# Hybrid stick-breaking and sparse attention block: two row blocks taken into the folds, six raw buffers, an output projection in units

## The chip, the cores and the metric

One Trainium2 chip, all eight cores, one program. The 1024 tokens are dealt out in turn: core c owns the queries c, c + 8, c + 16, ..., 128 of them, and computes their rows of the output. What all tokens share (keys and values of the sparse heads, the indexer's keys) each core computes for itself. The metric is the device time of the slowest core in microseconds, the median over several executions.

## The reference

```python
h = rmsnorm(x, norm_g)                       # x (1024, 2048) float32
proj = h @ w_in                              # sb_q, sb_k, sb_v, sb_gate, dq, dk, dv, dsa_gate, iq, ik, iw
# group A, 8 stick-breaking heads of 128, strictly causal
z = q @ k.T * scale
log_beta, log_1m_beta = log_sigmoid(z), log_sigmoid(-z)        # masked
w = exp(log_beta + reverse_cumsum(log_1m_beta) - log_1m_beta)
o_sb = head_rmsnorm(w @ v, sb_out_g) * silu(sb_gate)
# group B, 8 sparse heads, 2 kv heads, partial rotary
rel = relu(q_idx @ k_idx.T * idx_scale)      # 16 index heads of 64
sel = top_k(sum_i rel_i * w_idx_i, 256)      # causal, per query
o_dsa = head_rmsnorm(softmax(q @ k[sel].T * scale) @ v[sel], dsa_out_g) * silu(dsa_gate)
x = x + concat(o_sb, o_dsa) @ w_out
return rmsnorm(x, final_g)
```

## The kernel before

Every large product is a float32 product made of three matmuls on rounded parts: `hi*hi + hi*lo + lo*hi`. ScalarE makes the `hi` part (a copy to float32r) and VectorE the `lo` part (the difference). Three stages follow each other, each a block of its own with a barrier behind it.

**`project`** works through a list of weight units, `WU`, each loaded by SP into one of four `raw` buffers (`RAW`, line 69) of 128x1024 and split in pieces of 512 columns (`WP`, 245 of them, `SPLIT` = 4 split buffers). A buffer is loaded again when VectorE has split what was in it (`lo_made`). The order of the list, `weight_units` (L107 on), is the order of the work on every engine. Pieces 0 to 7: key blocks 0 and 1 together with the arrival of `x`. Piece 8: `iw`. Pieces 9 to 173: ten groups of 512 columns of the core's own projections (queries, index queries, sparse queries, gates), eight units each, with five quarters of the key blocks 2 and 3 between them. Pieces 174 to 206: the folds. Here the stick-breaking queries are multiplied into the key weights, which gives for each of the core's queries and each head a vector of 2048 dimensions, so that the scores need only `x`, never the keys. A fold `e` covers 256 dimensions; its four pieces make 12 matmuls of 128 columns each. `copy_fold` (ScalarE L610, VectorE L767) takes the result from PSUM to `fold_out`, and POOL stores it to DRAM (`folded`, L485). Then follow the two last quarters of key block 3 (pieces 207, 208), the row blocks 7 down to 0, and key block 4. A row block i has the 128 rows of (query, head) pairs of 16 queries against their first 128(i+1) tokens; its weights are the folds, loaded from DRAM into `raw` like any other unit, two units to a block. TensorE's line for these, and for key blocks, is L921 to L923; for own projections L929 to L931; for folds L1045 to L1047.

Behind a row block stands a chain: `put_out` (VectorE, PSUM to `stage`), `mask_rows` (POOL), `share_rows` (ScalarE, two sigmoids into `share` and `left`; waits until the block before is stored), `scan_rows` (VectorE, a reversed running product), `weigh_rows` (POOL, `share*left`, then `*rstd`, then the store to `weights`). Beside it run the steps of the sparse indexer, spread over pieces by `place_indexer`: positions and angle tables (`trig`), index keys (`keys`), index queries (`queries`), 16 index heads (`head`) and the first 10 of 32 rounds of the top 256 (`round`, 8 keys a round). In `before` they all stand behind the folds, pieces 207 to 244.

**`stick_values`** loads the row weights back, turns them (`s_w_rows` to `s_w_hi`, `s_w_lo`), and in 16 steps k multiplies them with `x` and then with the value weights. VectorE does the 22 late rounds beside it, two a step, and rotates the keys of the first sparse set at step 13.

**`attend`** loads gates, second keys and values, makes `silu`, rotates the second keys on POOL, and runs the 8 sparse heads in 11 slots, with scores in two PSUM buffers (`sc`). In each slot: score, lowest value and bias (`lowest`), exponential, turn of the weights, value, norm, `mix`, turn of the result (`turn_m`), one stick head's result beside it. Only behind the last slot comes the output projection, 32 units of 128x1024 (16 passes x 2 halves of the columns), with four raw buffers and six split ones. Then the residual is added and the final norm applied.

## Time and profile before

| | us |
|---|---|
| median of 3 runs | 796.66 (794.9 to 805.52) |
| the profiled execution | 793.72 |
| its span, slowest core (core 1) | 791.9 |
| spans of the eight cores | 768.8 to 791.9 |
| TensorE busy | 697.2 (88%) |
| VectorE, ScalarE, POOL busy | 503.9, 360.9, 137.8 |
| moved by DMA | 136 MB, 172 GB/s on average |

The busy times are of core 1. The granted clock is that of TensorE as the records have it, 1.0 for 2.4 GHz. A row of a group of instructions gives count, busy time, mean length of one, and behind the second bar the idle time of the engine before them with what ended it. Matmuls overlap, so the time that one costs is read from start to start, not from its length.

### The profile page before, as it was taken

What the parts mean: (1) busy time and instruction counts of PE and PEld (TensorE: products, weight loads), DVE (VectorE), ACT (ScalarE), POOL (GpSimd) and SP (SyncE); (2) the same over time, 40 slices, a digit from 0 to 9 for tenths busy, and PEclk for the clock granted to TensorE, in tenths of its full rate; (3) what the DMA queues carried; (4) which work ended last, traced back from release to release, by engine and by line L of the source; (5) the groups of instructions that cost most, each with busy time, mean ns of one, the idle gap of its engine ahead of it and who ended that gap; (6) DMA issues with size and microseconds to landing.
All of it is one profiled execution on the core that took longest, in us unless ns stands there. A gap on an engine that the chain in (4) does not pass through costs nothing. (4 is left out here: it accounts for less than half of the span.)

```text
span 791.9 us, 9239 instructions; the slowest of 8 cores (768.8 to 791.9 us)
## 1 busy us (share of the span) xinstructions
PE 697.2 (88%) x3465; PEld 593.5 (75%) x3465; DVE 503.9 (64%) x674; ACT 360.9 (46%) x526; POOL 137.8 (17%) x112
## 2 busy tenths in 40 slices
PE   4999989999998899998979999299999996675984
PEld 3789667777766899986868898189999995565863
DVE  4665755576577445654667798479888454664665
ACT  4664645565566345613334441143433423444563
POOL 1000100000000000102044442022322320635000
PEclk9877888888888558999989999689999998898998
DMA  5757776787799566873212230665333205412783
GB/s 158 220 174 194 227 239 211 252 252 247 251 305 289 192 203 207 259 228 97 80 53 77 74 104 28 187 257 174 108 141 126 106 1 184 169 55 80 251 291 121
DMA packets 44507, 136.03 MB, mean 172 GB/s; under 512 B 4928, under 2 KB 13264, under 8 KB 43952
## 3 DMA queue, kind: packets, MB, share of 16 engines
q1 hardware_dynamic: 39776, 118.92, 46.5%
q0 software_dynamic: 4688, 16.53, 6.1%
q8 instruction: 27, 0.44, 0.2%
q14 instruction: 16, 0.13, 0.1%
HBM read 119.18 MB, written 16.25 MB: 171 GB/s over the span
## 5 line engine op out<-in xcount | busy, mean ns | idle before, releaser
L690 DVE TENSOR_TENSOR w_lo<-raw,w_hi 128x512 fp32r<-128x512 f32 (+1 forms) x245 | 169.0, 716 | 129.0 <-ACT w_hi L549 125.0
L549 ACT ACTIVATE w_hi<-raw 128x512 fp32r<-128x512 f32 (+1 forms) x245 | 147.9, 627 | 156.6 <-PE acc L923 63.3
L921 PE MATMUL acc<-y_hi,w_hi 128*128 128x512 f32 (+3 forms) x352 | 136.6, 388 | 14.4 <-DVE w_lo L690 12.3
L922 PE MATMUL acc<-y_lo,w_hi 128*128 128x512 f32 (+3 forms) x352 | 135.4, 385 | 0.0
L923 PE MATMUL acc<-y_hi,w_lo 128*128 128x512 f32 (+3 forms) x352 | 135.2, 384 | 0.0
L921 PEld LDWEIGHTS acc<-y_hi,w_hi 128*128 128x128 f32 x352 | 71.1, 202 | 28.5 <-DVE w_lo L690 11.0
L929 PE MATMUL acc_own<-w_hi,own_hi 128*128 128x512 f32 x160 | 72.6, 454 | 9.6 <-DVE w_lo L690 8.9
L922 PEld LDWEIGHTS acc<-y_lo,w_hi 128*128 128x128 f32 x352 | 71.2, 202 | 11.3
L923 PEld LDWEIGHTS acc<-y_hi,w_lo 128*128 128x128 f32 x352 | 70.9, 201 | 11.4
L930 PE MATMUL acc_own<-w_lo,own_hi 128*128 128x512 f32 x160 | 69.3, 433 | 0.0
L931 PE MATMUL acc_own<-w_hi,own_lo 128*128 128x512 f32 x160 | 69.3, 433 | 0.0
L1340 PE MATMUL s_u<-s_w_hi,s_x_hi 128*128 128x512 f32 (+1 forms) x192 | 66.5, 346 | 0.0
L1342 PE MATMUL s_u<-s_w_hi,s_x_lo 128*128 128x512 f32 (+1 forms) x192 | 66.4, 346 | 0.0
L1341 PE MATMUL s_u<-s_w_lo,s_x_hi 128*128 128x512 f32 (+1 forms) x192 | 66.4, 346 | 0.0
L1208 POOL TENSOR_TENSOR s_v<-s_v_raw,s_v 128x1024 fp32r<-128x1024 f32 x16 | 39.6, 2475 | 119.1 <-ACT s_v L1223 119.1
L929 PEld LDWEIGHTS acc_own<-w_hi,own_hi 128*128 128x128 f32 x160 | 34.6, 216 | 26.7 <-DVE w_lo L690 17.4
L1223 ACT ACTIVATE s_v<-s_v_raw 128x1024 fp32r<-128x1024 f32 x16 | 17.0, 1059 | 77.3 <-PE s_o L1355 77.3
L1572 ACT ACTIVATE a_wo_hi<-a_wo_raw 128x1024 fp32r<-128x1024 f32 x32 | 33.9, 1061 | 20.6 <-DMA a_wo_raw<-in_w_out 16.7
L1663 DVE TENSOR_TENSOR a_wo_lo<-a_wo_raw,a_wo_hi 128x1024 fp32r<-128x1024 f32 x26 | 31.9, 1226 | 17.3 <-ACT a_wo_hi L1572 17.0
L931 PEld LDWEIGHTS acc_own<-w_hi,own_lo 128*128 128x128 f32 x160 | 34.9, 218 | 7.1
L930 PEld LDWEIGHTS acc_own<-w_lo,own_hi 128*128 128x128 f32 x160 | 35.0, 219 | 6.0 <-issue 0.3
L1286 DVE SCALAR_TENSOR_TENSOR s_u_lo<-s_u,s_g,s_u_hi 128x1024 fp32r<-128x1024 f32 x16 | 20.5, 1284 | 29.7 <-ACT s_u_hi L1232 29.7
(234 smaller groups left out, 1336.4 us busy)
## 6 DMA issues: line engine op xcount, KB each, us to landing
raw<-in_w_own SPq DMA_DIRECT2D x80, 512.0 KB, 5.5
a_wo_raw<-in_w_out SPq DMA_DIRECT2D x32, 512.0 KB, 4.7
raw<-in_x_t SPq DMA_DIRECT2D x16, 512.0 KB, 5.0
raw<-in_w_fold SPq DMA_DIRECT2D x16, 512.0 KB, 4.3
folded<-fold_out POOLq DMA_DIRECT2D x8, 1024.0 KB, 6.1
raw<-folded SPq DMA_DIRECT2D x16, 512.0 KB, 4.5
s_x_raw<-in_x_nat SPq DMA_DIRECT2D x16, 512.0 KB, 3.4
s_v_raw<-in_w_sbv SPq DMA_DIRECT2D x16, 512.0 KB, 4.3
```

Source lines behind the costliest of these rows:

```text
L549: nc.scalar.activation(w_hi[r][:, 0:width], src[:, cols], ACT.Copy).then_inc(hi_made, 1)
L690: nc.vector.tensor_tensor(w_lo[r][:, 0:width], src[:, cols], w_hi[r][:, 0:width].bitcast(F32), ALU.subtract).then_inc(lo_made, 1)
L921: nc.tensor.matmul(out, w_hi[r][:, cols], y_hi[:, k, toks], start=k == 0, stop=False)
L922: nc.tensor.matmul(out, w_hi[r][:, cols], y_lo[:, k, toks], start=False, stop=False)
L923: mm = nc.tensor.matmul(out, w_lo[r][:, cols], y_hi[:, k, toks], start=False, stop=k == KT - 1)
L929: nc.tensor.matmul(out, own_hi[:, k, :], w_hi[r][:, cols], start=k == 0, stop=False)
L930: nc.tensor.matmul(out, own_hi[:, k, :], w_lo[r][:, cols], start=False, stop=False)
L931: mm = nc.tensor.matmul(out, own_lo[:, k, :], w_hi[r][:, cols], start=False, stop=k == KT - 1)
L1208: nc.gpsimd.tensor_tensor(v[k % 2][:, :, 1, :], v_raw[k % X_RAW][:].rearrange("p (h d) -> p h d", d=P), v[k % 2][:, :, 0, :].bitcast(F32), ...
L1340: nc.tensor.matmul(out, x_hi[k % 2][:, tile], w_hi[:, j, rows], start=j == 0, stop=False)
L1341: nc.tensor.matmul(out, x_hi[k % 2][:, tile], w_lo[:, j, rows], start=False, stop=False)
L1342: mm = nc.tensor.matmul(out, x_lo[k % 2][:, tile], w_hi[:, j, rows], start=False, stop=last)
```

## The change

*Order of the list.* Key block 3's quarters all move ahead of the folds (`OWN_KV` = 8). After each fold from the second on stands a piece `direct`, the same 256 dimensions of the row blocks 7 and 6, split from `fold_out` itself; those blocks are neither stored in `folded` nor loaded back. `direct` writes both accumulators, 24 matmuls a piece.

```diff
-OWN_KV = 5
+OWN_KV = 2 * KV_QUARTERS
+DIRECT = (ST - 1, ST - 2)
+STORED = ST - len(DIRECT)
...
     for e in range(FOLDS):
         out += every("fold", e)
-        if e in (2, FOLDS - 1):
-            out += [quarters.pop(0) for _ in range(2 if e == FOLDS - 1 else 1)]
-    for i in reversed(range(ST)):
+        if e:
+            out.append(("direct", e - 1, 0))
+    out.append(("direct", FOLDS - 1, 0))
+    for i in reversed(range(STORED)):
         out += every("rows", i)
...
+            def direct(e, p):
+
+                first, second = DIRECT
+                if e == 0:
+                    pe.wait_ge(read_out, BLOCK_NO["rows", second] - 1)
+                wait_piece(p)
+                r = p % SPLIT
+                for i in DIRECT:
+                    for c in range(FOLD_CHUNKS):
+                        k, keys = FOLD_CHUNKS * e + c, row_keys(i)
+                        at = ((i - STORED) * FOLD_CHUNKS + c) * P
+                        for s in range(0, keys, HALF):
+                            toks = slice(s, min(s + HALF, keys))
+                            out = acc[BLOCK_NO["rows", i] % 2][:, toks]
+                            nc.tensor.matmul(out, w_hi[r][:, at:at + P], y_hi[:, k, toks], start=k == 0, stop=False)
+                            nc.tensor.matmul(out, w_hi[r][:, at:at + P], y_lo[:, k, toks], start=False, stop=False)
+                            mm = nc.tensor.matmul(out, w_lo[r][:, at:at + P], y_hi[:, k, toks], start=False, stop=k == KT - 1)
+                    if i == first and e == FOLDS - 1:
+                        mm.then_inc(row_summed, 1)
+                mm.then_inc(piece_done, 1)
```

*Raw buffers.* `share` and `left` get tiles of their own, which serve as raw buffers 4 and 5 until the first fold; from there on four remain.

```diff
+        share = sb("share", [P, SEQ])
+        left = sb("left", [P, SEQ])
+        raw += [share, left]
...
+    late = SLOT["w", next(u for u, (kind, _, _) in enumerate(WU) if kind == "fold")]
+    used, out = {r: [] for r in range(RAW_WIDE)}, []
+    for i in range(len(RAW_ITEMS)):
+        free = range(RAW_WIDE if i < late else RAW)
+        r = min(free, key=lambda r: used[r][-1] if used[r] else r - RAW_WIDE)
```

*Copies of the folds* stand right behind the split of the piece two later (`COPY_FOLDS`), no longer four later, and read PSUM strided and write `fold_out` in runs of four, where they read in runs and wrote strided.

*Indexer.* Tables, key rotation and the rotation of the index queries go into the stage of the folds; both halves of the doubled queries are made ahead (`double_queries`, two tiles `twos`); `queries` and the first `head` share piece 219. 8 rounds stay in `project`, 24 are late.

*Row weights.* `left` is made before `share`, and only `share` waits for the store. VectorE multiplies behind its scan, POOL only stores; `rstd_col` goes in as the scale of the splits in `stick_values`.

```diff
+                dve.wait_ge(shared, 2 * (row_no(i) + 1))
+                n = row_keys(i)
+                nc.vector.tensor_tensor(share[:, 0:n - 1], share[:, 0:n - 1], left[:, 1:n], ALU.mult).then_inc(weighed, 1)
...
-                                     ACT.Copy).then_inc(w_hi_made, 1)
+                                     ACT.Copy, scale=rstd_col[:, j:j + 1]).then_inc(w_hi_made, 1)
```

*`stick_values`* takes over from `attend`: the loads of the gates, of the second keys and of the first values, the sigmoid on ScalarE and the product `silu` on POOL (k = 6), a second product with the head gains (k = 10), and the rotation of the second keys on POOL behind step 15. The first keys are rotated on VectorE at k = 10 in place of 13.

*`attend`* keeps one buffer for scores; the freed banks let the output projection begin. It runs 9 steps; the stick heads' results are mixed in place, turned in two batches of four, and give units 0 to 7 (columns 0 to 1023, added to `x2` in the middle of the steps) and 8 to 15 (columns 1024 to 2047). The sparse heads' units follow.

```diff
+            for t in range(DSA_HEADS + 1):
+                if t:
+                    for c in two:
+                        turn("w", t - 1, c)
+                if t < DSA_HEADS:
+                    score(t)
+                if t >= 2:
+                    project_out(2 * (t - 1))
+                if t == VALUES_AT[1]:
+                    for c in two:
+                        turn("v", 1, c)
+                if t == 1:
+                    turn_sb(0)
+                if t:
+                    value(t - 1)
+                if t == 1:
+                    turn_sb(1)
+                    project_out(0)
+                    project_out(1)
+                if t >= 2:
+                    turn_m(t - 2)
+                    project_out(2 * (t - 1) + 1)
+            for u in range(2 * DSA_HEADS, len(OUT_UNITS)):
+                if u == 2 * DSA_HEADS + 3:
+                    turn_m(DSA_HEADS - 1)
+                project_out(u)
```

VectorE's order in a step is: two copies of turned weights, `invert`, `mix(t - 2)`, `lowest(t)`, split of unit 2t, split of unit 2t + 1, `variance`, `split_m(t - 2)`. ScalarE's is: the two units' `hi`, the exponential, `square`, `split_m`. `lo` parts of the units are all made by VectorE; POOL made six before.

## Rows read from the trace of the kernel before

**Rows 1.** Spans and granted clocks of all cores.
```profile
core 1: 791.9 us, clock 0.881
core 4: 776.5 us, clock 0.941
```

**Rows 2.** Busy times by stretch of core 1; columns in the first line.
```profile
core 1: us, PE busy (x) PEld busy (x) DVE busy (x) ACT busy (x) POOL busy (x), PEclk, DMA share, GB/s
11.00:74.50 63.50, 61.41 (x257) 51.23 (x258) 43.00 (x42) 39.18 (x44) 0.00 (x0) 0.82 0.62 181
74.50:259.30 184.80, 172.31 (x662) 134.32 (x662) 114.64 (x180) 107.28 (x180) 7.71 (x11) 0.81 0.79 253
259.30:394.00 134.70, 128.31 (x695) 117.32 (x696) 70.65 (x102) 54.87 (x74) 14.34 (x21) 0.84 0.57 182
262.00:292.00 30.00, 29.85 (x143) 29.88 (x143) 13.07 (x17) 12.13 (x17) 2.36 (x3) 0.51 0.57 191
394.00:497.10 103.10, 97.83 (x514) 84.72 (x513) 82.20 (x83) 37.49 (x53) 39.38 (x31) 0.97 0.20 65
...
521.10:657.60 136.50, 135.77 (x833) 122.88 (x833) 102.26 (x112) 47.67 (x50) 39.56 (x16) 1.00 0.33 115
657.60:686.00 28.40, 15.26 (x72) 12.57 (x72) 15.19 (x24) 14.37 (x31) 14.29 (x6) 0.82 0.56 192
686.00:730.00 44.00, 31.09 (x207) 27.52 (x207) 26.65 (x82) 19.39 (x45) 16.92 (x14) 0.92 0.27 95
730.00:782.30 52.30, 48.20 (x193) 36.68 (x193) 33.51 (x30) 28.61 (x29) 1.65 (x1) 0.97 0.69 231
```

**Rows 3.** TensorE in order of time: start, length, engine, line; three stretches.
```profile
100.92 0.43 PE L922 MATMUL acc<-y_lo,w_hi 128*128 128x512 f32 x1
...
101.71 0.43 PE L922 MATMUL acc<-y_lo,w_hi 128*128 128x512 f32 x1
...
323.79 0.27 PE L1045 MATMUL rel<-q_hi,w_hi 128*128 128x128 f32 x1
...
324.12 0.28 PE L1045 MATMUL rel<-q_hi,w_hi 128*128 128x128 f32 x1
...
484.03 0.39 PE L921 MATMUL acc<-y_hi,w_hi 128*128 128x512 f32 x1
...
484.71 0.39 PE L921 MATMUL acc<-y_hi,w_hi 128*128 128x512 f32 x1
```

**Rows 4.** Waits, 85 to 245 (SP, core 1) and 80 to 245 (cores 1, 4).
```profile
SPq L428 <- DVE w_lo L690: 134.7, 74, 6.6
...
ACT w_hi L549 <- DMA raw<-in_w_own: 33.6, 32, 2.5
...
PEld acc_own L929 <- DVE w_lo L690: 26.7, 25, 2.4
```

**Rows 5.** The page: rate in 40 slices, the splits' group, landing of own units.
```profile
GB/s 158 220 174 194 227 239 211 252 252 247 251 305 289 192 203 207 259 228 97 80 53 77 74 104 28 187 257 174 108 141 126 106 1 184 169 55 80 251 291 121
...
L690 DVE TENSOR_TENSOR w_lo<-raw,w_hi 128x512 fp32r<-128x512 f32 (+1 forms) x245 | 169.0, 716 | 129.0 <-ACT w_hi L549 125.0
...
raw<-in_w_own SPq DMA_DIRECT2D x80, 512.0 KB, 5.5
```

**Rows 6.** ScalarE and TensorE in order of time around the second row block's store.
```profile
408.56 0.95 ACT L650 ACTIVATE q_idx<-stage 128x896 f32<-128x896 f32 x1 [8.87 <-DMA weights<-q_idx]
...
411.31 0.79 PE L963 MATMUL acc_own<-k_hi,q_parts 128*128 128x512 f32 x1 [5.27 <-ACT relus L639]
```

**Rows 7.** The chain that ended last, at the head of the last stage.
```profile
662.83 8.32 DMA d_k_swap<-proj
...
678.57 4.54 POOL a_silu L1523
```

**Rows 8.** VectorE's groups in the last stage, shapes kept apart.
```profile
L1663 DVE TENSOR_TENSOR a_wo_lo<-a_wo_raw,a_wo_hi 128x1024 fp32r<-128x1024 f32 x26 | 31.9, 1226 | 17.3 <-ACT a_wo_hi L1572 17.0
...
L1624 DVE COPY a_w_t<-a_tr 128x512 f32<-128x512 f32 x16 | 10.2, 682 | 1.8 <-PE a_tr L1736 1.8
```

More of the change, by code:

```diff
@@ L136, in unit_width @@
         return IW_WIDTH
-    return PIECE if kind == "kv" and n >= JOINT_KV else UNIT
+    return PIECE if kind == "direct" or kind == "kv" and n >= JOINT_KV else UNIT
 def split_pieces():
@@ L225, in place_indexer @@
 def place_indexer():
-    steps = ([("pos", 0, 9.0)] + [("trig", n, 1.3) for n in range(TRIG_STEPS)] + [("keys", 0, 1.0), ("turn", 0, 2.0)]
-             + [("queries", n, 4.0) for n in range(2)] + [("keys", 1, 5.0), ("keys", 2, 2.0)] + [("head", h, 1.4) for h in range(IDX_HEADS)]
-             + [("round", r, 2.45) for r in range(ROUNDS)])
+    tables = ([("pos", 0, 7.0)] + [("trig", n, 1.3) for n in range(TRIG_STEPS)] + [("turn", 0, 2.0), ("keys", 0, 7.0), ("keys", 1, 5.0)])
+    scores = ([("queries", n, 1.3) for n in range(2)] + [("head", h, 1.4) for h in range(IDX_HEADS)]
+              + [("round", r, 2.45) for r in range(ROUNDS)])
     out, room = {}, 0.0
-    for p in range(END["fold", FOLDS - 1] + 1, len(WP)):
+    for p in range(END["own", OWN_GROUPS - 1] + 1, END["fold", FOLDS - 1]):
+        room += 3.5 if WU[WP[p][0]][0] == "direct" else 0.4
+        while tables and room > 0:
+            kind, n, cost = tables.pop(0)
+            out.setdefault(p, []).append((kind, n))
+            room -= cost
+    assert not tables
+    out[END["fold", FOLDS - 1] + 1] = [("keys", 2)]
+    out[END["direct", FOLDS - 1]] = [("double", 0)]
+    room = 0.0
+    for p in range(END["direct", FOLDS - 1] + 3, len(WP)):
         kind, n, _ = WU[WP[p][0]]
@@ L261, with project @@
     READ_AFTER.setdefault(p_, []).append(s_)
+COPY_FOLDS = {}
+for e_ in range(FOLDS):
+    at_ = END["fold", e_]
+    COPY_FOLDS.setdefault(at_ - 2 + (SPLIT if e_ == 0 else 2), []).append(FOLD_PARTS * e_)
+    COPY_FOLDS.setdefault(at_ + (SPLIT if e_ == 0 else 1), []).append(FOLD_PARTS * e_ + 1)
 SHARE_AT = {READ_AT[s_] + 1: s_[1] for s_ in BLOCKS_OF["rows"]}
[L264 removed]
 SCAN_AT = {READ_AT[s_] + 2: s_[1] for s_ in BLOCKS_OF["rows"]}
[L268 removed]
+def project(nc, sem, a, own_nat, folded, weights, proj, trig, own_trig, rstd_col, work, best, ident, stage, last_stored):
     with ExitStack() as ctx:
```

609 lines of the change are left out of this document (333 added, 276 removed).

## The prediction

> **What bounds the kernel now.** I read the page, then the spans and clocks of all cores, then the busy times by stage, then the lines inside the stages that the change touches. The eight cores run the same program, and the slowest sets the time: core 1, 791.9 us at a mean granted clock of 0.881, against 776.5 us at 0.941 for core 4 [rows 1]. So I work on core 1 and look at core 4 only where its faster clock shows another limit. The profiled execution took 793.7 us, 1.8 more than its span and 2.9 less than the median of the runs, 796.7.
>
> The stage table [rows 2] shows TensorE busy nearly everywhere: 97.8 of 103.1 us over the row blocks 5 to 0 and the last key block, 135.8 of 136.5 in the stick-breaking values. There only less TensorE work or a better clock could help. Elsewhere it is not full, or full at a slow clock. In the own projections (74.5 to 259.3) it looks busy for 172.3 of 184.8 us, but the matmuls there need less than that. The 24 us between 497.1 and 521.1, which no row of the table covers, hold a reload of the row weights from DRAM that the change leaves alone. From 657.6 to 686.0 it has 15.3 in 28.4, and from there to 730.0 it has 31.1 in 44.0, while the output projection waits with 48.2 us of work of its own until 730.0. And in the folds it is full but slow: 29.9 of 30.0 us busy at a granted clock of 0.51 [rows 2], which is near the 1.2 GHz level.
>
> **Unit prices.** At the full 2.4 GHz level, three matmuls of 512 columns on from one start is 0.68 us (484.03 to 484.71), so 0.227 each, and three of 128 columns 0.33 us (323.79 to 324.12), so 0.111 each. In the own stage, at a granted 0.81, three of 512 take 0.79 (100.92 to 101.71), so 0.262 each [rows 3]. One of 384 columns lies between, about 0.172, an estimate from the other two.
>
> **Part 1, six raw buffers.** `share` and `left` become raw buffers 4 and 5 until the first fold. In the own stage SP's queue waits 134.7 us for `w_lo` before it may reload a buffer, ScalarE waits 33.6 us for `raw<-in_w_own`, and on core 4 TensorE waits 26.7 us for `w_lo` [rows 4]. A transfer of 512 KB lands 5.5 us after its issue; behind it come the splits of its two pieces, 0.72 us each on VectorE and about as much on ScalarE ahead of it [rows 5]. A buffer turns round in about 5.5 + 3 x 0.7 + 0.4 for the issue (an estimate) = 8.0 us, and four of them give one unit per 2.0 us. TensorE needs 6 x 0.262 = 1.57 us for it. Six buffers allow 1.3 us a unit; then the channel decides. It averaged 253 GB/s here [rows 2], with 305 in one slice of the page [rows 5]; at 305 a unit takes 1.72 us. The stage's work on core 1 is 480 matmuls for the 80 own units, 120 for five key-block quarters, 48 small ones for `iw` (0.111/0.85, estimated): 600 x 0.262 + 48 x 0.131 = 163.5 us of the 184.8. So 21 us are to be had at most; I take 15, because the stage starts and ends with waits that stay. Bounds: 2 (the channel is already full) and 25. On core 4 the same count at 0.227 is 142 us of 179, so there more is won, about 25; it is not the slowest core. The first stage (11.0 to 74.5, TensorE 61.4 of 63.5 busy) gains 2, bounds 0 and 5. Three more quarters of key block 3 move into the own stage, 72 x 0.262 = 19 us; before, they stood in and behind the folds at about the same price, so this is nil.
>
> **Part 2, row blocks 7 and 6 inside the folds.** The matmuls are the same: per chunk of 128 dimensions nine of 512 and three of 384 columns, 16 chunks, 16 x (9 x 0.227 + 3 x 0.172) = 41 us, and 384 fold matmuls of 0.111 = 43 us. What goes is the round trip of these two blocks through DRAM (four raw loads of 512 KB, a quarter of each store) and eight splits on each engine become eight direct ones, so no saving there; both engines have slack beside TensorE (70.7 and 54.9 of 134.7 us). What can be won is the clock: the region 259.3 to 394.0 takes 134.7 us, less 19.3 for the three quarters is 115.4, against 84 of full-clock work. The folds alone, 128-column matmuls, lie at 0.51 for 30 us [rows 2], 15 us of work lost. After the change each fold pair is followed by a direct piece of 24 wide matmuls, 5.1 us. That may raise the clock sooner, but the first two folds still stand alone at the head of the stage, so I keep the 30 slow microseconds and credit only what else falls away: 7 us. Bounds: 0, and 20 if no slow stretch comes. The angle tables and key rotation move from row blocks 7 and 6 into this stage, onto engines with slack; nil, 4 us if VectorE delays a fold copy. The copies of folds keep their 512 elements and change which side is strided; half or double of today's price would still be hidden behind the direct pieces.
>
> **Part 3, index heads and row weights.** The product `share*left` goes from POOL to VectorE and the factor `rstd` into the later split, so a block's store starts earlier. Now ScalarE stands 8.87 us for a store, with the heads' `relus` queued behind it, and TensorE loses 5.27 us [rows 6]. After the change block 6's `share` stands behind block 7's store in the same way, and behind it the new query splits of piece 219. Following the queue from the end of block 7 (counting 1.2 us for each 1024-column operation, as a split of that width on VectorE takes [rows 8]: copy, mask, two sigmoids and their table, a scan at twice that, the product; and 4 for the store, an estimate beside the 5.5 of a raw load) gives about 14 us, against 11 to 12 us until TensorE reaches the first query turn: a stall of 3, then two turns with a split between, 3 more. Before these were 3.5 + 5.3. Net -1, bounds -5 and +5.
>
> **Part 4, the values stage.** It gains work on side engines: one sigmoid of 2048 columns, two POOL products of 4.54 us [rows 7], the rotation of key set 0 at step 10 beside two rounds, one round more (24 late ones in place of 22). A step takes 136.5/16 = 8.5 us; VectorE is busy 102.3 of 136.5. At step 10 it has two splits, two rounds of two operations and three rotations, nine operations at 1.2 us, some 11 us of work, and ScalarE's sigmoid with its table comes between a split of `v` and the sums' split. I take +3, bounds 0 and +8.
>
> **Part 5, the last stage.** On the chain now lie the landing of `d_k_swap`, 8.32 us, three POOL rotations, and the product of `silu`, 4.54 us, before the first `m` can be made [rows 7]. All this moves into the values stage, where POOL is busy for 39.6 of 136.5 us. Then 16 of the 32 output units go between the sparse steps. TensorE's whole work from 657.6 to 782.3 is 15.3 + 31.1 + 48.2 = 94.6 us of 124.7 [rows 2]. A step costs TensorE 46.4/8 = 5.8 of that, less the excess of the slow clock, say 4.7, plus two units of 6 x 0.227 = 2.7: 7.4 us. VectorE's step: two copies of 0.68, `lowest` and two splits at 1.23, and about 1.2 of small ones (an estimate), 6.3 us [rows 8]. So TensorE bounds the steps by a small margin. First units: t = 0 and 1 carry the batch of stick heads on VectorE, about 26 us from the stage's start before the regular steps. Then seven steps of 7.5 are 53, the last 16 units 16 x 1.36 = 22, in all 101 to 103 in place of 124.7. I take -22. Bounds: -30 (no idle time at all) and -10 (only the prelude is won and the steps run one engine behind the other).
>
> **Sum.** -2 - 15 - 7 - 1 + 3 - 22 = -44 us. 793.7 - 44 = 749.7; with the 2.9 us to the median, 752.6, rounded to 752.
>
> **Rivals.** (a) *The transfers are the limit already.* For it: the average of 253 GB/s at a DMA share of 0.79 [rows 2]. Against: 305 in one slice [rows 5]. Part 1 then gives 2 instead of 17, the result is 767. (b) *The interleaved steps run in a chain.* `sc` has one buffer instead of two, so score t+1 waits for `lowest` t, and a VectorE queue that waits for `squared` holds back the next split. For it: the margin of 7.4 over 6.3 us, before any wait. Then half of part 5's gain goes: 12 us less, 764. (c) *The other side: the granted clock falls with the denser work.* Core 1 was at 0.81 in the own stage, and at 1.00 through 521.1 to 657.6 [rows 2]. If the slowest core now stays at 0.81 to the end, its TensorE work behind the folds, 97.8 + 135.8 + 94.6 = 328 us, grows by 0.035/0.227 = 15%, +49 us: 801, slower than before. It decides once some 300 us more are held at 0.81. Against it: 99% busy at 1.00 in the values stage. The Trainium skill (TensorE: Matmul & The Clock Gate, Seeing it yourself) says that a die goes to 13/16 of its clock once a third core on it runs dense matmuls, and stays there while the load lasts. By that rule the result would be near 801; the full clock of core 1 in its densest stage disagrees with it. (d) *The change doesn't do what it says*: the split of block 6's share and the query turns queue badly and the wait of 5.27 us only moves and grows to 12; 759, inside the main range.
>
> **How the numbers follow.** The main case 0.60, on its own 733 to 768; (a) 0.15; (b) 0.14; (a) and (b) together, 779, 0.04; (c) 0.07. The bounds of the terms are mostly independent; to hold 8 in 10 I take 728 to 783, which leaves out (c) and the best corner. A measurement of this kernel tells about 2% (780.7 and 812.6 us) from no change. Faster by more than that: 0.60 + 0.15 + 0.14 and half of 0.04, 0.91; within: 0.07; slower: 0.02, for (c) with (b).
>
> **What would show it.** Part 1: the own stage of core 1 near 190 us with eight quarters in it, GB/s near 290, hardly a wait of TensorE for `w_lo`. Part 2: from the first fold to block 5's start 105 to 110 us, and where the clock is at 0.5. Part 3: one TensorE gap of about 3 us at the first query turn. Part 4: 139 us. Part 5: steps of 7.5 us without gaps over 1 us, TensorE's end some 102 us behind the stage's start. I am wrong if the own stage keeps its length, if VectorE ends every step of the last stage, or if clocks below 1.00 cover stages that were at 1.00.

## The result, and the profile after

The kernel after takes 726.65 us (median of 4 runs, 723.26 to 728.16) against 797.24 for the kernel before beside it: ratio 0.913, 95% interval 0.910 to 0.916. It is faster by 70.6 us. The forecast was 752, range 728 to 783: the sign is right, the size is 25 us short, just outside the range.

The profiled execution took 726.04 us. Spans and granted clocks of two cores; the eight stand in two groups, four at 0.917 to 0.925 and four at 0.959 to 0.966:

```profile
core 4: 724.0 us, clock 0.917
core 6: 697.9 us, clock 0.966
```

The slowest is now core 4. Its busy times by stretch, to be held against core 1 in [rows 2]. The stretches are: the first stage (key blocks 0 and 1); the own stage (the core's own projections) up to the first fold; the folds with the direct pieces, and below them the part at half clock; row blocks 5 to 0 with the last key block; the values; the last stage (`attend`).

```profile
core 4: us, PE busy (x) PEld busy (x) DVE busy (x) ACT busy (x) POOL busy (x), PEclk, DMA share, GB/s
11.00:71.70 60.70, 60.69 (x256) 51.07 (x257) 43.52 (x44) 40.43 (x48) 0.81 (x1) 0.85 0.72 220
71.70:249.70 178.00, 177.07 (x735) 144.08 (x735) 118.95 (x182) 111.32 (x181) 7.14 (x11) 0.87 0.85 263
249.70:346.00 96.30, 91.94 (x579) 84.65 (x578) 55.53 (x89) 35.78 (x62) 13.61 (x19) 0.91 0.52 169
258.00:268.00 10.00, 10.00 (x41) 9.23 (x41) 4.50 (x9) 3.27 (x6) 1.72 (x2) 0.50 0.69 247
346.00:454.20 108.20, 103.93 (x560) 90.36 (x558) 81.15 (x95) 44.45 (x61) 9.04 (x17) 0.98 0.24 82
475.00:614.50 139.50, 136.07 (x833) 123.01 (x832) 114.05 (x118) 49.61 (x50) 57.02 (x21) 1.00 0.38 137
614.50:714.40 99.90, 89.34 (x473) 74.14 (x472) 77.55 (x135) 56.56 (x98) 7.20 (x11) 0.91 0.58 195
```

Before they are compared, the bounds have to be put at the same work. Row block 5 has 768 tokens, so its matmuls alternate between 512 and 256 columns. In the kernel before it begins at 388.45 us, not at 394.0, where [rows 2] cuts; in the kernel after it begins at 345.68. Core 1 before, then core 4 after:

```profile
388.45 0.50 PE L921 MATMUL acc<-y_hi,w_hi 128*128 128x512 f32 x1
...
389.26 0.28 PE L921 MATMUL acc<-y_hi,w_hi 128*128 128x256 f32 x1
```

```profile
345.68 0.40 PE L992 MATMUL acc<-y_hi,w_hi 128*128 128x512 f32 x1
...
346.39 0.28 PE L992 MATMUL acc<-y_hi,w_hi 128*128 128x256 f32 x1
```

Set against core 1 before, stage by stage, with these bounds:

| stage | before | after | measured | forecast |
|---|---|---|---|---|
| first stage | 63.5 | 60.7 | -2.8 | -2 |
| own stage, folds ahead of row block 5 | 314.0 | 274.0 | -40.0 | -22 |
| row blocks 5 to 0, last key block | 108.6 | 108.5 | -0.1 | -1 |
| reload of the row weights | 24.0 | 20.8 | -3.2 | 0 |
| values | 136.5 | 139.5 | +3.0 | +3 |
| last stage | 124.7 | 99.9 | -24.8 | -22 |
| tail, start | 20.6 | 20.6 | 0 | 0 |
| sum (spans 791.9 and 724.0) | | | -67.9 | -44 |

Of the 24 us between the two sums, 18 lie in the second line. With three more quarters in it the own stage was to go from 184.8 to 189 and took 178.0, 11 us less; from there to row block 5, 129.2 us before, 103 were forecast and 96.0 measured, 7 less. Two things can be read there at once. The half clock, which covers the first folds on every core before, for 24 to 34 us, is 10 us on core 4 and absent there on the other seven cores, which have 3 to 7 us later in the folds. And the own stage hardly waits. Waits of core 4 between 80 and 240 us, which answer to [rows 4] (core 6, at full clock, has 4.7 us in the second of them, where core 4 before had 26.7):

```profile
ACT w_hi L597 <- DMA raw<-in_w_own: 3.8, 7, 1.1
...
PEld acc_own L1000 <- DVE w_lo L750: 3.8, 8, 1.1
```

What remains idle are single gaps of TensorE. Three that the change made, in order of time, each with what ended it:

```profile
301.60 0.80 PE L1135 MATMUL acc<-y_hi,w_hi 128*128 128x512 f32 x1 [3.60 <-DVE w_lo L743]
...
360.73 1.94 PE L1024 MATMUL acc_own<-ident,relus 128*128 128x128 f32 x8 [3.52 <-DVE q_parts L910]
...
575.90 0.39 PE L1485 MATMUL s_o<-s_v,s_u_hi 128*128 128x256 f32 x1 [1.86 <-DVE s_u_lo L1418]
```

The first is a direct piece whose split stands behind the last sine of the angle tables, the second the second turn of the index queries, the third the key rotation at step 10 of the values.

### The profile page after: what moved, and what is told of

Its sections match the earlier page's. It is cut to its first block and busy times, and to the rows that moved or that the text cites. A ratio compares the mean times of both kernels' runs of the same rounds, so it can differ in the third digit from the quotient of the medians.

```text
span 724.0 us, 9230 instructions; the slowest of 8 cores (697.9 to 724.0 us)
## 1 busy us (share of the span) xinstructions
PE 666.4 (92%) x3465; PEld 573.9 (79%) x3465; DVE 504.9 (70%) x683; ACT 351.0 (48%) x520; POOL 98.8 (14%) x91
## 5 line engine op out<-in xcount | busy, mean ns | idle before, releaser
L750 DVE TENSOR_TENSOR w_lo<-raw,w_hi 128x512 fp32r<-128x512 f32 x178 | 120.0, 691 | 65.9 <-ACT w_hi L597 61.8
L597 ACT ACTIVATE w_hi<-raw 128x512 fp32r<-128x512 f32 x178 | 109.1, 629 | 101.5 <-PE acc L994 47.0
L992 PE MATMUL acc<-y_hi,w_hi 128*128 128x512 f32 (+3 forms) x288 | 110.4, 383 | 11.0 <-DVE w_lo L750 11.0
L993 PE MATMUL acc<-y_lo,w_hi 128*128 128x512 f32 (+3 forms) x288 | 109.8, 381 | 0.0
L994 PE MATMUL acc<-y_hi,w_lo 128*128 128x512 f32 (+3 forms) x288 | 109.7, 381 | 0.0
L992 PEld LDWEIGHTS acc<-y_hi,w_hi 128*128 128x128 f32 x288 | 57.9, 201 | 20.8 <-DVE w_lo L750 11.0
L993 PEld LDWEIGHTS acc<-y_lo,w_hi 128*128 128x128 f32 x288 | 57.9, 201 | 9.4
L1352 ACT ACTIVATE s_v<-s_v_raw 128x1024 fp32r<-128x1024 f32 x16 | 17.0, 1064 | 78.6 <-PE s_o L1487 78.6
L1472 PEld LDWEIGHTS s_u<-s_w_hi,s_x_hi 128*128 128x128 f32 x192 | 36.3, 189 | 5.1 <-DVE s_x_lo L1413 1.0
L1474 PEld LDWEIGHTS s_u<-s_w_hi,s_x_lo 128*128 128x128 f32 x192 | 36.2, 188 | 4.3
L1473 PEld LDWEIGHTS s_u<-s_w_lo,s_x_hi 128*128 128x128 f32 x192 | 36.2, 189 | 4.1
```

Source lines behind the costliest of these rows:

```text
L597: nc.scalar.activation(w_hi[r][:, 0:width], src[:, cols], ACT.Copy).then_inc(hi_made, 1)
L750: nc.vector.tensor_tensor(w_lo[r][:, 0:width], src[:, cols], w_hi[r][:, 0:width].bitcast(F32), ALU.subtract).then_inc(lo_made, 1)
L992: nc.tensor.matmul(out, w_hi[r][:, cols], y_hi[:, k, toks], start=k == 0, stop=False)
L993: nc.tensor.matmul(out, w_hi[r][:, cols], y_lo[:, k, toks], start=False, stop=False)
L994: mm = nc.tensor.matmul(out, w_lo[r][:, cols], y_hi[:, k, toks], start=False, stop=k == KT - 1)
L1472: nc.tensor.matmul(out, x_hi[k % 2][:, tile], w_hi[:, j, rows], start=j == 0, stop=False)
```

## Experiments, first round: one part alone in the kernel before

The clocks of cores differ from run to run, and from chip to chip, so parts are compared on cores at the same clock. "At full clock" is a core without a long stretch at 0.81. Each time is the median of its executions, each ratio is to the kernel before on the same chip. Spans of stages are those of the one profiled execution of each kernel.

**Six raw buffers alone.** `b_six_raw` is the kernel before with

```diff
-RAW = 4
+RAW = 4
+RAW_WIDE = RAW + 2
...
+        free = range(RAW_WIDE if i < late else RAW)
...
+    nc = bacc.Bacc("TRN2", target_bir_lowering=False, num_devices=CORES, dynamic_dma_scratch_size=8192)
```

The last line stands in the kernel after too. It does not make the gain: `a_four_raw` below keeps it with four buffers, and its own stage is not short.

> The kernel before with two more raw buffers up to the first fold and nothing else changed. The theory (a buffer's turn-round bounded the own stage, and part 1 of the prediction was sized too small): the own stage of core 1, 184.8 us, falls to what its matmuls need, about 164 at a granted clock of 0.81, and less where the clock is better; the whole kernel is 18 to 28 us faster, ScalarE's wait for raw<-in_w_own falls from 33.6 us to under 10. The prediction's own figure for this part was 17 in all. The rival, that the transfers were the limit already: 0 to 5 us faster, the wait of ScalarE stays above 25 us, and the units land later than 5.5 us after their issue.

Measured 787.18 against 796.7, ratio 0.990 (0.986 to 0.994): 9.5 us, half of what I expected. By cores it is two stories. Stretches from the start of the own stage to the first fold, and from there to the end of the last key block, of core 4, at full clock in both: before, then with six buffers.

```profile
67.40:247.90 180.50, 152.98 (x662) 114.33 (x663) 115.83 (x185) 108.69 (x185) 7.73 (x11) 1.00 0.82 266
247.90:484.90 237.00, 224.98 (x1208) 200.38 (x1208) 151.80 (x183) 89.73 (x124) 54.58 (x52) 0.91 0.40 129
```

```profile
64.60:222.40 157.80, 150.05 (x664) 115.08 (x663) 116.35 (x182) 109.18 (x183) 7.39 (x11) 1.00 0.95 296
222.40:467.50 245.10, 234.87 (x1208) 209.96 (x1208) 153.07 (x183) 90.26 (x124) 54.56 (x52) 0.87 0.38 125
```

The own stage of this core loses 22.7 us, and then the channel is full: 296 GB/s at a DMA share of 0.95, and ScalarE still waits 17.3 us for raw units, where under 10 were expected. The pair of cores is a favourable one: over all cores at full clock the stage goes from 178.3 us (six cores of before) to 159.4, 18.9 less. Core 4 also gives 8.1 us back behind the first fold, where the half clock is longer in this execution. Other cores of the same execution ran 160 us of it at 0.81 and gained little:

```profile
23.00:183.00 160.00, 159.12 (x661) 131.83 (x660) 106.24 (x147) 96.53 (x144) 5.26 (x7) 0.80 0.77 236
```

That is core 2; the spans of the slowest core, beside it, and of the full-clock core above:

```profile
core 3: 782.3 us, clock 0.894
core 4: 758.4 us, clock 0.926
```

Between own stage and first fold the two cores at 0.81 take 170.3 and 170.9 us, the two at 0.81 of before 183.3 and 187.7: 14.9 less. In all five executions at least one pair of cores was so, so the slowest core gained 9.5, while the cores at full clock end at 758.8 us on average, against 783.7 for the cores of before on this chip.

**The two last stages alone.** `b_last_stages` has the first stage of before, `stick_values` and `attend` of after.

> The first stage of the kernel before, the two other stages of the kernel after (gates, second keys and first values taken into the values stage, the output projection in units between the sparse steps). Prices parts 4 and 5 by themselves. If the two stages carry their gain wherever they stand: last stage 124.7 to 100, values stage 136.5 to about 139, the kernel 20 to 24 us faster. The prediction's figure was 19. The rival, that the short last stage in the kernel after comes from the better clocks that followed its shorter first stage: the last stage takes 108 us or more here, and the kernel is 8 to 15 us faster.

Measured 776.25, ratio 0.977 (0.972 to 0.981): 20.5 us by the medians, 18.6 by the ratio. Values and last stage of core 4 there:

```profile
520.30:659.80 139.50, 136.07 (x833) 122.96 (x832) 108.97 (x112) 49.47 (x50) 57.01 (x21) 1.00 0.40 137
659.80:761.40 101.60, 87.95 (x473) 73.29 (x472) 77.34 (x135) 56.50 (x98) 7.24 (x11) 0.95 0.57 192
```

139.5 and 101.6, as in after. Parts 4 and 5 stand by themselves; the rival that borrowed their gain from the clock falls.

**Is it the idle time ahead of the folds?** `b_quarter_ahead`:

```diff
+    out.append(quarters.pop(0))
     for e in range(FOLDS):
         out += every("fold", e)
-        if e in (2, FOLDS - 1):
-            out += [quarters.pop(0) for _ in range(2 if e == FOLDS - 1 else 1)]
+        if e == FOLDS - 1:
+            out += [quarters.pop(0) for _ in range(2)]
```

> The kernel before with one quarter of key block 3 moved from behind the third fold to ahead of the first; amount of work unchanged. Tells two causes of the 30 us at half clock apart. If the idle 2.9 us of TensorE just ahead of the first fold start it: no idle time there now, the stretch at 0.5 vanishes on most cores, and the region from the first fold to row block 5 is 8 to 15 us shorter. If 128-column matmuls by themselves bring it and only wide ones between them raise the clock again: the folds are at 0.5 as before or longer, and the time changes by less than 3 us.

796.22, ratio 0.999 (0.995 to 1.002). Core 1 from its first fold on:

```profile
256.90:274.90 18.00, 16.48 (x146) 16.25 (x144) 12.25 (x16) 11.82 (x17) 1.82 (x2) 0.99 0.79 226
274.90:329.00 54.10, 54.10 (x247) 53.52 (x248) 26.48 (x33) 24.54 (x33) 4.43 (x5) 0.50 0.59 199
```

The wait ahead of the first fold is gone, and the clock falls all the same, 18 us later, and stays down for 54.1 us with TensorE busy for every one of them. But there is idle time in the first of the two rows, 1.5 us, and it stands exactly where the clock falls. The rows of TensorE: the last wait before the fall, the first wide matmul behind the stretch, and the first matmul at the short length again.

```profile
274.84 0.45 PE L1046 MATMUL acc_own<-q_hi,w_hi 128*128 128x128 f32 x1 [1.52 <-ACT fold_out L611]
...
326.07 0.73 PE L922 MATMUL acc<-y_hi,w_hi 128*128 128x512 f32 x1
...
329.17 0.41 PE L923 MATMUL acc<-y_lo,w_hi 128*128 128x512 f32 x1
```

The wait is one for a fold's copy on ScalarE, which itself waited 2.29 us for the store of an earlier fold. In the kernel before, the last wait ahead of the fall is the one in front of the first fold, on core 1:

```profile
262.15 0.33 PE L1045 MATMUL acc_own<-q_hi,w_hi 128*128 128x128 f32 x1 [2.89 <-issue]
```

So the first theory falls only in its narrow form. The profiles of this case hold 174 falls to the half clock among the folds, over all kernels and cores, and they agree on two things. Each begins in a wait of TensorE of 0.6 to 4.2 us between or ahead of the 128-column matmuls, or less than 3 us behind it; not every such wait brings one. And the clock comes back 2 to 6 us after the first wide matmul, not before. The kernel before holds the counter-test: on core 3 the last five folds, 240 narrow matmuls or 27 us, ran without a wait, and the clock stayed at 1.00; on cores 2 and 4 to 7 a wait of 1.3 to 1.8 us stood among them, and each had a second fall, of 10 to 24 us. Core 3 of before, from the end of its one half clock to the end of the folds:

```profile
276.00:306.80 30.80, 30.59 (x255) 29.71 (x254) 20.73 (x28) 19.18 (x28) 3.54 (x4) 1.00 0.81 265
```

The Trainium skill (TensorE: Matmul & The Clock Gate, HAM oscillation — how this bites in real kernels) ties the half clock to waits between groups of matmuls. The fall behind the 1.52 us agrees with it; the 54.1 us at 0.50 behind it, with TensorE busy for 54.1, are not made of waits. They end with the wide matmuls.

**The copies alone.** `b_copies` has the form of after for reading PSUM and writing `fold_out`.

> The kernel before with the copies of the folds in the form of the kernel after: PSUM is read strided, fold_out is written in runs of four. Order, waits and sizes unchanged. Each copy should fall from 1163 to about 600 ns on ScalarE and from 1150 to about 690 on VectorE. If the copies were hidden, as the prediction had it: the time changes by less than 3 us. If they held back the folds at either clock: 5 us faster or more, and the region from the first fold to row block 7 is shorter by that.

```profile
L610 ACT ACTIVATE fold_out<-acc_own 128x512 f32<-128x512 f32 x8 | 4.7, 587 | 4.3 <-DMA folded<-fold_out 2.9 <-DMA own_nat<-work 1.3
```

1163 to 587 ns, and nothing gained: 795.51, 0.999 (0.997 to 1.002). The length of the copies was hidden.

## Second round: what the folds' gain is

**Wide matmuls put between the folds of before.** `b_wide_between`:

```diff
+                if part == FOLD_PARTS - 1 and h0:
+                    pe.wait_ge(read_out, BLOCK_NO["kv", KV_BLKS - 2])
+                    for n in range(24):
+                        nc.tensor.matmul(acc[0][:, 0:HALF], w_hi[r][:, 0:P], y_hi[:, n % KT, 0:HALF], start=True, stop=True)
```

> The kernel before with 24 extra matmuls of 512 columns in the last piece of each of the eight folds, their result unused: what the direct pieces are in the kernel after, as work alone, 192 matmuls or 43.6 us at full clock. If wide matmuls between the folds keep the clock up: no stretch at 0.5 over 10 us in the folds, and the folds' region grows by only 18 to 24 us, since the 50 us at 0.5 (25 us of work lost) are won back; the kernel is 18 to 26 us slower than before. If the low clock comes from something else, such as the start of this stage: the stretches stay and it is 40 us slower or more.

The added matmuls are 192 of 512 columns, 43.6 us at 0.227. 819.24 against 796.74: 22.5 us of time for them. No core has a half clock of more than 10.2 us in the folds. Core 0, the folds, and first fold to last key block:

```profile
252.70:349.20 96.50, 96.30 (x601) 87.05 (x602) 36.40 (x48) 33.68 (x47) 6.79 (x8) 0.96 0.48 158
252.70:516.20 263.50, 254.33 (x1400) 222.18 (x1400) 149.87 (x180) 89.55 (x124) 53.88 (x52) 0.97 0.36 114
```

**Wide matmuls taken out of after.** `a_no_direct` leaves the matmuls of direct pieces 1 to 6 out.

> The kernel after without the wide matmuls of the direct pieces 1 to 6 (144 of 192 are left out, so the scores of row blocks 7 and 6 are incomplete; their splits stay). The work left out is 6 x 5.1 = 31 us at full clock. If wide matmuls between the narrow ones keep the clock up: a stretch of 40 us or more at 0.5 comes back in the folds, and the stage shrinks by only 10 to 18 us. If the half clock of the kernel before came from elsewhere: the clock stays as in after and the stage shrinks by 25 to 31.

The profiled execution took 714.75, less than after; no core was at 0.81 in it. Core 6, first fold to last key block, the folds' stretch at half clock, and the wait with which it begins:

```profile
230.30:434.10 203.80, 188.21 (x999) 170.95 (x998) 136.59 (x184) 80.00 (x122) 22.64 (x35) 0.82 0.38 122
254.00:322.00 68.00, 58.58 (x257) 56.51 (x258) 38.83 (x65) 23.48 (x41) 8.75 (x13) 0.50 0.44 139
```

```profile
253.78 0.45 PE L1116 MATMUL acc_own<-q_hi,w_hi 128*128 128x128 f32 x1 [1.91 <-DVE w_lo L750]
```

The same stretch of after, also core 6, and ahead of it the own stage:

```profile
64.20:230.60 166.40, 163.75 (x735) 129.67 (x736) 119.06 (x184) 111.89 (x185) 7.92 (x12) 1.00 0.95 290
230.60:429.30 198.70, 191.31 (x1137) 170.69 (x1135) 136.81 (x184) 80.37 (x122) 22.65 (x35) 0.97 0.38 125
```

With 31 us of work less, the stretch is 5 us *longer*: 68 us at 0.50 are back. I had expected it 10 to 18 shorter; TensorE also stood 1.8 to 2.0 us per fold for splits, which the wide matmuls cover in after. The two runs show it from both sides. Wide matmuls between the folds end a half clock that a wait has brought: in the kernel before they cost half of their own time, in the kernel after less than nothing. They do two things at once, they fill the waits and they follow them; no run here parts the two.

**Copies in after.** `a_copies` puts the old form back.

> The kernel after with the copies of the folds in the form of the kernel before: PSUM read in runs, fold_out written strided. Each copy takes 1163 instead of 600 ns on ScalarE and 1150 instead of 692 on VectorE. Both engines now have the tables, the direct splits and the copies beside the folds, so the dearer form may not be hidden any more: 3 to 8 us slower than after if it is on the path; within 2 us if it is still hidden, as it was in the kernel before.

In three of its five executions some cores had a mean clock of 0.80 to 0.89, and it took 744.6 to 783.6, so its median says nothing; the others took 729.7 and 730.7. First fold to last key block is 200.3 to 202.0 us on its full-clock cores 2 to 5, against 198.8 to 201.2 in after. Hidden still, or 1 to 2 us.

## Third round: buffers and quarters in after

> The kernel after with four raw buffers throughout, else unchanged. In the kernel before two more buffers shortened cores at full clock by about 23 us, and made a pair of cores or more sit at a granted clock of 0.81 for some 160 us, so that the slowest core gained only 8 to 10. If the same holds in the kernel after: own stage of a core at full clock 161 to about 180 us, no core at 0.81, the kernel 8 to 13 us slower than after (735 to 740). If part 1 is worth what the prediction gave it: 743. If the buffers matter more now because eight quarters stand in the own stage: 745 or more.

`a_four_raw` (`RAW_WIDE = RAW`): 740.28, 0.9275 of before (0.922 to 0.933), against 0.913: 11.6 us slower than after by the ratios. The time is what was expected. The own stage is not: 180 us was expected of a core at full clock, and from own stage to first fold its eight cores take 189.5 on average, with eight quarters in it. Those of before took 180.1 with five, its six cores at full clock 178.3, on another chip. So with four buffers too, three more quarters cost 9 to 11 us, not the 16.3 of their 72 matmuls at 0.227.

> The kernel after with three of the eight key-block quarters taken out of their places between the own units and put one behind the other ahead of the first fold; the same work. The theory: with six raw buffers the own stage waits for transfers (156.5 us on a full-clock core for 142 us of matmuls), so a quarter between own units, which loads 0.26 MB for 6.5 us of matmuls, costs 1.5 us there and 5.5 behind the stage: the kernel is 10 to 15 us slower than after on full-clock cores, 6 to 12 in its time, 733 to 739. The rival is the prediction's step (the same price wherever they stand, nil): within 3 us of after.

`a_quarters_last`:

```diff
-OWN_KV = 2 * KV_QUARTERS
+OWN_KV = 5
...
+    out += [quarters.pop(0) for _ in range(3)]
     for e in range(FOLDS):
```

721.11: faster than after, not slower. Two things were mixed in it. It ran on a chip whose 0.81 stretches were short (15 us and less), and `place_indexer`, which spreads the indexer's steps over the pieces by their estimated cost, had moved the sines one piece forward, which removed the 3.6 us gap. So I ran it again beside after and beside its proper base, after with the sines moved, on one chip:

> The kernel after, unchanged, as a base for the three beside it on one chip. Expected: 0.913 of before, within 0.4%.

> The same kernel as a_quarters_last: three of the eight key-block quarters ahead of the first fold instead of between own units. Moving them also moved the sines one piece forward, so its fair base is the kernel with the sines moved, on the same chip. If quarters between own units are cheaper (1.5 to 2.1 us each instead of 5.4): 8 to 12 us slower than that base on full-clock cores, and 4 to 10 in its time. If their place is nil, as the prediction had it: within 2 us of the base.

> The kernel after with the cost that the planner puts on the load of the positions lowered from 7.0 to 6.2, which moves the sines (table step 8) one piece forward, from the first piece of the fourth fold to the direct piece before it. In the kernel after VectorE stands 3.6 us for the last sine, then TensorE 3.6 us ahead of the next direct piece, and 3 to 10 us at half clock follow. If that placement is what costs it: the gap goes, the half clock goes on most cores, 4 to 6 us faster than after. If the work only pushes the same wait to the next piece: within 2 us of after.

`a_again` 729.24 (0.914), `a_quarters_last_b` 731.7. Full-clock cores of the two, own stage to first fold and on to the last key block: core 4 of `a_again`, core 6 of `a_quarters_last_b`.

```profile
65.40:234.20 168.80, 165.26 (x736) 129.78 (x736) 118.98 (x184) 111.54 (x185) 7.93 (x12) 1.00 0.95 288
234.20:434.10 199.90, 191.22 (x1137) 170.73 (x1135) 136.69 (x184) 80.32 (x122) 22.63 (x35) 0.97 0.38 124
```

```profile
65.10:240.70 175.60, 167.54 (x735) 128.24 (x736) 117.62 (x184) 109.79 (x185) 8.49 (x13) 1.00 0.91 281
240.70:440.20 199.50, 192.92 (x1137) 172.18 (x1135) 136.67 (x184) 80.23 (x122) 22.16 (x34) 0.97 0.38 120
```

The same quarters in a row cost 6.8 us more than between own units (over all cores 6.7 at full clock, 7.5 at 0.81). Against the proper base, whose eight cores all ran at 0.81, it is 7.0 us, 186.8 against 179.8: less than the 8 to 12 expected, and far from nil. The times of the three kernels can't be told apart. A quarter moves 0.26 MB for 5.4 us of matmuls; between own units it fills time in which TensorE would wait for weights. `a_sines` (position cost 7.0 to 6.2 in `place_indexer`) removed the gap at L1135, as expected, but not 4 to 6 us: it shortened the stretch from the first fold to the last key block from 199.9 to 197.6 us, the average of eight cores; its time, 0.915 of before (0.909 to 0.922), can't be told from that of after.

> The kernel after, but the two extra raw buffers come in only with the first own unit, not in the first stage. The 0.81 clock of some pairs of cores begins at 23 to 34 us, in the first stage. If the denser first stage starts it: no core at 0.81, the slowest core 15 to 20 us shorter, 706 to 712. If the dense own stage is what brings it: it begins later on some pair and the time is within 4 us of after.

`a_six_late` (extra buffers from the first own unit on) took 727.84, 0.910 (0.902 to 0.919), on the chip with the short 0.81 stretches; cores 2 and 3 had none before 112 us, cores 6 and 7 had one at 22 us with four buffers still, and all had them in the own stage. So later buffers don't avoid the short stretches. The stretch of 160 us did not come in any profile on this chip, so for that one the theory stays open.

## Fourth round: a version that beats both

Three moves: sines one piece forward; rotation of the first sparse keys at step 13 (`KEYS_AT`), where no late round is left; the two query turns at pieces 218 and 220 in place of 219 both.

```diff
-KEYS_AT = 10
+KEYS_AT = 13
...
+AT_PIECE.update({first_: [("queries", 0)], first_ + 2: [("queries", 1)], first_ + 3: [("head", 0), ("head", 1)],
```

> As the one with the sines moved, and the rotation of the first sparse keys moved from step 10 of the values stage, where VectorE also runs two of the late rounds, to step 13, where none is left. The gap of 1.86 us behind step 10 goes: 1.5 to 2 us faster than with the sines alone, unless the second keys, which wait for the first, now land too late for the last stage (then 2 us slower or more).

> The same kernel as a_sines_keys, as a base for the query turns on one chip and to settle whether it beats after: 0.905 of before, within 0.4%.

`a_sines_keys`: ratio 0.905 (0.901 to 0.909), beside 0.914 for after on that chip; the 1.86 us gap is gone. `a_sines_keys_b` took 703.2 in the one execution in which no core was at 0.81, and 720 to 741 in the others, so on that chip only the cores' stretches can be compared.

> The kernel with the sines and the key rotation moved, and the two index query turns set apart: the first at piece 218, the second at 220, heads from 221 on, where after has both and the first head at 219. In after TensorE stands 3.3 to 6.0 us for the second turn, because ScalarE's split of the first stands behind the sigmoids of block 6, which wait for POOL's mask. If this queue is the cause: the gap is under 1.5 us and the kernel 3 to 5 us faster than with sines and keys moved. If the wait only goes to the first head or to the row block behind it: within 2 us.

In after, ScalarE at the second turn (start, length, line; in brackets its idle time before):

```profile
356.62 0.95 ACT L702 ACTIVATE left<-stage 128x896 f32<-128x896 f32 x1 [1.65 <-POOL stage L546]
357.48 0.93 ACT L705 ACTIVATE share<-stage 128x896 f32<-128x896 f32 x1
358.32 1.00 ACT L682 ACTIVATE q_parts<-acc_own 128x1024 fp32r<-128x1024 f32 x1
```

The split of the first queries stands behind two sigmoids, which wait for POOL's mask. Set apart (`a_queries_apart`, core 4), the split comes first, and the second turn runs without a wait:

```profile
327.94 1.03 ACT L687 ACTIVATE q_parts<-acc_own 128x1024 fp32r<-128x1024 f32 x1 [0.95 <-PE acc_own L1029]
...
332.83 0.96 ACT L707 ACTIVATE left<-stage 128x896 f32<-128x896 f32 x1 [1.05 <-POOL stage L551]
...
336.14 1.04 PE L1029 MATMUL acc_own<-ident,relus 128*128 128x128 f32 x8
```

From the first fold to the last key block its eight cores take 190.7 us on average, against 197.0 in `a_sines_keys_b` on the same chip: 6.3 us, more than the gap, since the half clock behind it goes too. Its two executions without a core at 0.81 took 695.7 and 698.2, the other two 714.2 and 729.9. Beside after:

> The kernel after, unchanged, beside the best version on one chip. 0.914 of before; cores at full clock end at 698 to 712 us, cores with the 160 us at 0.81 at 717 to 728.

> The kernel with sines, key rotation and query turns moved, beside after on one chip. At each clock state its cores end 8 to 12 us earlier than those of after: 687 to 697 at full clock, 706 to 718 with the 160 us at 0.81; the time is 1.2 to 1.6% below after.

713.31 (0.897 of before, 0.889 to 0.905) against 726.74 (0.912, 0.904 to 0.920). That is 13.4 us, 1.8%, faster than after; the slowest of its six executions, 715.1, lies 7.9 us below the fastest of the five of after.

## Why the prediction was right and wrong

With the runs, the gain of one core at full clock (core 4 before, core 6 after) splits up: first stage -3.2; six buffers -22.7 in the own stage; three more quarters there +8.6; first fold to last key block -38.3, of which 16.3 are the quarters' own 72 matmuls of 0.227; reload -1.7; values +3.2; last stage -24.7; tail +0.2. In all -78.6, from 776.5 to 697.9. Three steps of the prediction failed: the kept 30 us at half clock, the price of the quarters, and the clock of the slowest core.

**Part 1, the buffers (forecast -17).** The mechanism was right: the wait for raw units fell from 33.6 us to 3.8 [rows 4]. So was the size for the core on which it was worked out: on cores at 0.81 the own stage lost 14.9 us to the buffers alone, 15 was the term. A core at full clock gained 18.9 on average; 25 was given for core 4. But the kernel gained 9.5 alone and 11.6 within after, because its slowest core is now one that runs 160 us at 0.81. The step that failed is the one that took the slowest core's clock as given. Core 1 was at 0.81 already in the profiled execution [rows 2], but only 17 of 71 executions of before, `b_copies` and `b_quarter_ahead` show any core below 0.905 on average. And in after the clock of such a core comes back at 194 us; 55 us at 1.00 in place of 0.81 are worth 8.5 us (an estimate: 55.0 x 0.035/0.227), which no term of the sum has.

**Part 1, the quarters ("so this is nil").** This step failed outright. I priced a quarter at its matmuls wherever it stands. In a stage that waits for its weights three of them cost 8.6 us at six buffers (8.7 on cores at 0.81) and 9 to 11 at four, in place of 16.3 and more: some 7 us gained that the sum does not have. I had the number for it, 172.3 busy in 184.8 [rows 2] with need of 163.5, and used it only for the buffers.

**Part 2 (forecast -7).** The largest miss on a core at full clock, and a wrong choice between two bounds that I had written down. "I keep the 30 slow microseconds" is the failed step: the stretch gained 38.3 - 16.3 = 22.0, of which about 15 is the clock (an estimate: 9% of 237.0 us lost before, 3% of 198.7 after) and about 7 the rest. My upper bound was 20. The reason that I gave was that the first two folds still stand alone. They do, 10.7 us of them, and on seven of eight cores the clock did not fall there. The fall before came with the wait of 2.89 us ahead of the first fold. A quarter stands in front of the first fold now, as in `b_quarter_ahead`, and that wait is gone. On the eighth, core 4, a wait of 0.76 us between the first two folds is followed by the fall at 258.0, and the direct pieces end it after 10 us:

```profile
255.96 0.30 PE L1116 MATMUL acc_own<-q_hi,w_hi 128*128 128x128 f32 x1 [0.76 <-ACT fold_out L659]
```

I also read the slow stretch on core 1 alone; five other cores had a second one, core 4 13 us from 306. And the region up to 394.0 that I set against 84 us of full-clock work holds 5.5 us of row block 5. That the copies would cost the same was wrong (half), that they are hidden was right.

**Part 3 (-1).** The stall at the second turn came as drawn, 3.5 us and 0.8 behind it on core 4, up to 5.3 on other cores (6.0 in `a_again`), with 3 to 7 us of half clock behind it. At equal bounds the stage is shorter by 0.1 us. It holds both turns of the query now, 16 small matmuls which stood ahead of row block 5 before with a gap of 3.5 us, and it lost the wait of 5.27; the two are not priced apart.

**Part 4 (+3).** Measured +3.0, with the 1.86 us behind step 10 as the one gap over a microsecond.

**Part 5 (-22).** Measured -24.8, and -20.5 for parts 4 and 5 alone (-18.6 by the ratio) where 19 was the sum. Steps take 6.9 us, not 7.5, bound by TensorE without a gap: the step's own work was put 0.5 too high. The stage took 99.9 instead of 101 to 103.

**The rivals.** (a) holds in its half: after the change the channel is the limit of a full-clock own stage, at 290 GB/s, but only after the gain. (b) did not come. (c) came in part: pairs of cores at 0.81, but for 160 us, and no core of after stayed there to the end. (d) The wait is 3.3 to 6.0 us, not 12.

## What to carry to other kernels

Before moving work that needs few bytes, ask what the stage at its new place waits for: in a stage that waits for its loads such work costs a fraction of its own time, here about half. When rows show narrow matmuls at half clock, look for the wait of TensorE just ahead of the fall, even one of 1 us, and for the next wide matmuls behind it: fill the wait, and put wide work that is needed anyway between the narrow; it may be free. And read the clocks of all cores over several executions before taking the slowest core of one profile as the baseline: on one chip six buffers in place of four brought a pair at 0.81 in five executions of five, and took back half of the gain.

## What was not expected of the hardware

The clock of 0.81 came in pairs of cores, and in the profiles of after always for 160 us from 34 us on. It is not bound to that place: cores 6 and 7 of `a_copies` had it for 160 us from 290 on, and cores 0 and 1 of before from 18 to 317 us, but for short parts at half clock. Core 4 of after, then core 6 beside it in the same execution:

```profile
34.00:194.00 160.00, 159.07 (x653) 131.37 (x652) 104.61 (x150) 95.60 (x148) 5.79 (x8) 0.80 0.78 240
194.00:249.00 55.00, 55.00 (x238) 44.27 (x237) 40.21 (x61) 38.33 (x64) 1.90 (x4) 1.00 0.94 286
```

```profile
34.00:194.00 160.00, 157.35 (x735) 126.15 (x734) 117.20 (x171) 108.05 (x170) 6.30 (x9) 1.00 0.90 274
```

In 15 executions of after every one had two to eight such cores by their mean clock (below 0.94); those cores end at 722.2 us on average (66 of them), the others at 703.7 (54), 18.5 us apart. The prediction's rule from the Trainium skill (TensorE: Matmul & The Clock Gate, Seeing it yourself), a whole die at 13/16 for as long as the load lasts, fits the level alone: pairs fell, not dies, and the clock came back at 194 us with TensorE busy for 55.0 of the next 55.0. On another chip the same level came in short stretches; core 4 of `a_quarters_last`:

```profile
42.00:57.00 15.00, 15.00 (x66) 12.85 (x65) 9.62 (x10) 8.76 (x10) 0.00 (x0) 0.81 0.80 192
57.00:63.00 6.00, 6.00 (x28) 4.90 (x27) 4.81 (x6) 2.07 (x3) 0.00 (x0) 0.99 0.64 188
```

There the kernel took 721.11, and 731.7 on the chip with the long ones. Six buffers don't always bring it: two of the four executions of `a_queries_apart` had no such core. What sets which pair falls, and for how long, stays open; no run here controls it.

A copy of 512 elements a partition from PSUM is half as dear on ScalarE when the read is strided and the write goes in runs of four (587 to 600 ns) as the other way round (1163), and on VectorE it takes 690 ns against 1147.
